# Hybrid attention and convolution block on 8 cores: six places for w_out, four of its loads without the wait for the convolution's last store, half of the scaling on VectorE, gates without the wait for g1

**Profiler page.** The page is one execution under the profiler, slowest core; times in us unless marked ns, Lnnn a source line. Parts: engine busy times, 40 slices in busy tenths (PEclk is TensorE's granted clock), DMA queues, the critical chain, the costliest instruction groups (busy, mean ns, idle before and its releaser), DMA issues.

```text
span 2295.4 us, 42855 instructions; the slowest of 8 cores (2285.5 to 2295.4 us)
## 1 busy us (share of the span) xinstructions
PE 2209.8 (96%) x13324; PEld 1278.0 (56%) x13324; DVE 1483.6 (65%) x2090; ACT 1054.0 (46%) x1871; POOL 830.9 (36%) x913
## 2 busy tenths in 40 slices
PE   4999999999998999998999999999999999999998
PEld 3555555555554888884666666644444444444443
DVE  5654256777767788875666666687566675555564
ACT  2652255656553333342455555468788871111111
POOL 0011287757532577755111111100000123445443
PEclk9999999999999999999999999999999999999999
DMA  9978547478865667576555554565656555444442
GB/s 260 263 231 237 158 136 205 129 183 216 220 164 156 204 133 164 123 236 208 177 184 184 184 184 148 184 208 163 172 133 153 184 173 210 183 169 183 166 165 111
DMA packets 128020, 415.53 MB, mean 181 GB/s; under 512 B 11316, under 2 KB 61620, under 8 KB 107448
## 3 DMA queue, kind: packets, MB, share of 16 engines
q1 hardware_dynamic: 104904, 319.45, 42.2%
q0 software_dynamic: 21168, 90.19, 17.4%
q10 hardware_dynamic: 1728, 3.15, 0.4%
HBM read 314.17 MB, written 155.19 MB: 204 GB/s over the span
## 4 chain that ended last, share of the span: by engine, by line
PE 85%; DMA 6%; DVE 4%; issue 3%; POOL 1%; ACT 1%; DVEq 0%; SPq 0%; ACTq 0%; POOLq 0%
PE ps L511 18%; PE ps L631 17%; PE ps L605 16%; PE ps L380 12%; PE ps L253 5%; PE ps L525 4%; PE ps L564 4%; DMA big<-x 3%; PE ps L532 2%; PE ps L447 1%; DMA big<-hTd 1%; PE ps L406 1%; PE ps L421 1%; POOL big L1998 1%; PE ps L577 1%
## 5 line engine op out<-in xcount | busy, mean ns | idle before, releaser
L511 PE MATMUL ps<-big 128*128 128x256 bf16 x4144 | 464.7, 273 | 12.9 <-DVE big L1142 10.0
L511 PEld LDWEIGHTS ps<-big 128*128 128x128 bf16 x4144 | 403.1, 98 | 74.2 <-issue 21.4
L605 PE MATMUL ps<-big 128*128 128x512 bf16 x1792 | 388.4, 379 | 3.3 <-DVE big L1574 1.5
L631 PE MATMUL ps<-big 128*128 128x512 bf16 x1792 | 387.3, 379 | 2.0 <-DVE big L1617 1.1
L380 PE MATMUL ps<-big 128*128 128x512 bf16 x1536 | 361.7, 380 | 0.0
L605 PEld LDWEIGHTS ps<-big 128*128 128x128 bf16 x1792 | 174.6, 98 | 216.0 <-issue 7.3
L631 PEld LDWEIGHTS ps<-big 128*128 128x128 bf16 x1792 | 175.2, 98 | 213.9 <-issue 2.9
L380 PEld LDWEIGHTS ps<-big 128*128 128x128 bf16 x1536 | 143.2, 98 | 144.8 <-issue 3.2
L2011 POOL TENSOR_TENSOR big<-big 128x512 bf16<-128x512 f32 x64 | 84.4, 1322 | 354.4 <-DVE big L1200 341.1
L1340 DVE TENSOR_TENSOR big<-ps,big 128x384 f32<-128x384 f32 (+1 forms) x192 | 121.2, 632 | 131.3 <-PE ps L408 130.9
L253 PE MATMUL ps<-big 128*128 128x512 bf16 x768 | 175.1, 385 | 8.1 <-DVE big L1300 5.0
(11 more groups left out here) (186 smaller groups left out, 3270.0 us busy)
## 6 DMA issues: line engine op xcount, KB each, us to landing
big<-x SPq DMA_DIRECT2D x64, 512.0 KB, 6.6
fd<-big SPq DMA_DIRECT2D x128, 256.0 KB, 3.0
big<-fd SPq DMA_DIRECT2D x32, 1024.0 KB, 7.0
big<-wsd SPq DMA_DIRECT2D x34, 896.0 KB, 8.2
big<-hsd SPq DMA_DIRECT2D x15, 1792.0 KB, 11.9
big<-w_ada SPq DMA_DIRECT2D x24, 1024.0 KB, 8.1
wsd<-big POOLq DMA_DIRECT2D x20, 1024.0 KB, 9.3
x1s<-big SPq DMA_DIRECT2D x32, 512.0 KB, 4.5
```

The lines of the kernel that those rows point to most:

```text
L511: mm = E.matmul(self.psf(b)[:, s * 256:(s + 1) * 256], lhsT=self.ws[tiles[s]][:, wi, k, :], rhs=h[:, hi, k, :], start=first and s == 0 and ...
L605: mm = E.matmul(self.psf(b), lhsT=self.w1t[q][:, wi, k, c * 128:(c + 1) * 128], rhs=h[hi][:, k, :], start=first and k == 0, stop=k == 3, s ...
L631: mm = E.matmul(self.psf(b), lhsT=rows[:, j, :], rhs=self.w2t[q][:, c, wi, :], start=first and j == 0, stop=j == 15, skip_group_check=True)
```

**Timings so far.**

| what | value |
|---|---|
| time, median of 3 runs | 2298.27 us (2298.15 to 2299.71) |
| time of the profiled execution | 2296.93 us |
| its span, slowest core | 2295.4 us |
| TensorE busy | 2209.8 us, 96% |
| VectorE, ScalarE, GpSimd busy | 65%, 46%, 36% |
| DMA from 1030 to 1040 us of the span | engines 100% busy, 326 GB/s |
| `dve_wo`, four combinations | from 1069.72: 1.21, 2.10, 1.23 and 1.23 us, to 1075.80 |

**Task.**

```python
h = rmsnorm(x, g_norm_mix) * (1.0 + scale1) + shift1
q, k, v, cb, cc, cx, g_a, g_b = split(h @ w_in)
y_attn = merged_dilated_attention(q, k, v) @ w_branch_attn
y_conv = (cb * causal_short_conv(cc * cx, conv_w)) @ w_branch_conv
merged = sigmoid(g_a + ba) * y_attn + sigmoid(g_b + bb) * y_conv
x = x + gate1 * (merged @ w_out)
h2 = rmsnorm(x, g_norm_mlp) * (1.0 + scale2) + shift2
x = x + gate2 * (square(relu(h2 @ w_mlp_in)) @ w_mlp_out)
return rmsnorm(x, g_norm_final)
```

**Modification.**

`w_out`'s eight pieces get six places (pieces 6 and 7 use those of 4 and 5 again); pieces 0, 1, 4 and 5 are loaded without the wait for `yd`. GpSimd scales pieces 0 to 3, VectorE 4 to 7 (`wo_scale`), and the four combinations are spread over VectorE's branches 5, 6 and 7. GpSimd's gates no longer stand behind a wait for g1, which moves into `wo_scale`. The load of h for tile 1 (`sp_h7(E, 1, 3)`) moves behind the w_out loads. The out products wait for the pieces and combinations they use, in steps.

```diff
--- before.py
+++ after.py
@@ -165,7 +165,7 @@
         self.h2s = bf16(64, 8 * 512).rearrange('p (k t) -> p k t', k=8)
         self.junk = bf16(72, D)
         self.g1b = [f32(130, 512), f32(74, 512)]
-        self.wof = [f32(k, D) for k in (180, 184, 196, 200)]
+        self.wof = [f32(k, D) for k in (196, 200, 180, 184, 64, 68, 64, 68)]
         self.xt = [f32(k, D) for k in (180, 184, 196, 200)]
         self.xn = [bf16(k, 2 * D).rearrange('p (h n) -> p h n', h=2)[:, :, 0:512] for k in (180, 184, 196, 200)]
 
@@ -438,7 +438,7 @@
 
         c, m = divmod(n, 3)
         if m == 0 and c == 0:
-            E.wait_ge(self.sem('hc'), 16)
+            E.wait_ge(self.sem('hTd'), 32)
         if m == 0 and c % 4 == 0:
             E.wait_ge(self.sem('wp%d' % (c // 4)), 96)
         w = self.wp[c // 4][(c % 4 // 2) * 3 + (1, 2, 0)[m]]
@@ -547,8 +547,10 @@
         h = (b11, b21, self.mt[3], self.mt[0], self.mt[1], self.mt[2], b22)[wi]
         if n == 0:
             if t == 0:
-                E.wait_ge(self.sem('wos'), 20)
+                E.wait_ge(self.sem('wos'), 8)
             E.wait_ge(self.sem('mrg'), 8 * (t + 1) if t < 7 else 62)
+        if t == 0 and n in (2, 4):
+            E.wait_ge(self.sem('wod'), 4 + 2 * n)
         if n % 2 == 0 and name == 'P5':
             E.wait_ge(self.sem('mt'), 4 * t + 1)
         if n == 4 and t == 7:
@@ -639,7 +641,7 @@
 
 
         E.wait_ge(sem('small'), 80)
-        E.activation(out=self.c_sig, in_=self.c_sb, func=AF.Sigmoid).then_inc(sem('csig'), 1)
+        E.activation(out=self.c_sig, in_=self.c_sb, func=AF.Sigmoid).then_inc(sem('cact'), 1)
         for i in range(4):
             self.act_row(E, i)
         self.act_hT(E, 0)
@@ -973,12 +975,12 @@
         E.tensor_copy(out=self.idb, in_=self.id32).then_inc(sem('consts'), 1)
         E.memset(self.onesb, 1.0).then_inc(sem('consts'), 1)
         E.memset(self.ones32, 1.0).then_inc(sem('consts'), 1)
-        E.wait_ge(sem('csig'), 1)
+        E.wait_ge(sem('cact'), 1)
         E.tensor_tensor(out=self.cact, in0=self.c_sb, in1=self.c_sig, op=ALU.mult).then_inc(sem('cact'), 1)
         for i in range(4):
             self.dve_var(E, i)
             self.dve_row(E, i)
-        E.wait_ge(sem('cact'), 1)
+        E.wait_ge(sem('cact'), 2)
         for cg in range(4):
             self.dve_ada_sums(E, cg)
         b = self.wait_full(E, 'modc')
@@ -1054,6 +1056,9 @@
                         self.dve_branch(E, t, f)
                         if i == 2 and t:
                             self.dve_flip(E, t - 1, 2 * f - 3)
+                    if t == 0 and i == 2:
+                        self.wo_scale(E, 4, 'wod')
+                        self.wo_scale(E, 5, 'wod')
                 if i == 1 and t:
                     self.dve_rstd2(E, t - 1)
                     E.wait_ge(sem('rstd2'), t)
@@ -1063,14 +1068,17 @@
             self.dve_c12(E, q + 3)
             for f in range(5, 8):
                 self.dve_branch(E, t, f)
+                if t == 0:
+                    if f == 5:
+                        self.wo_scale(E, 6, 'wod')
+                        self.wo_scale(E, 7, 'wod')
+                    for m in ((0,), (1,), (2, 3))[f - 5]:
+                        self.dve_wo(E, m)
                 if f == 6:
                     self.dve_mrg_sum(E, t, 0)
                 elif f == 5 and t == 7:
                     for m in range(3):
                         self.dve_w1(E, 0, m)
-            if t == 0:
-                for m in range(4):
-                    self.dve_wo(E, m)
 
 
         for n in range(14):
@@ -1394,12 +1402,28 @@
             E.wait_ge(sem('tap2'), c + 1)
             E.tensor_tensor(out=self.yT[:, c, :], in0=self.psf(b), in1=u, op=ALU.mult).then_inc(self.free[b], 1)
 
+    def wo_scale(self, E, k, done):
+
+
+        a11, a12, a22, s1 = self.wo[:4]
+        lo, hi = ((a11, s1), (a12, a22))[k // 4]
+        E.wait_ge(self.sem('g1b'), 32)
+        if k < 4:
+            E.wait_ge(self.sem('xt%d' % ((k + 2) % 4)), 144)
+        else:
+            E.wait_ge(self.sem('wof'), 32 if k < 6 else 64)
+        for half, w in enumerate((lo, hi)):
+            E.tensor_tensor(out=w[:, k % 4, :], in0=self.wof[k][:, half * 512:half * 512 + 512], in1=self.g1b[half],
+                            op=ALU.mult).then_inc(self.sem(done), 1)
+
     def dve_wo(self, E, i):
 
 
         a11, a12, a22, s1, s2, s3, s4 = self.wo
-        done = self.sem('wos')
-        E.wait_ge(done, 16 + i)
+        done = self.sem('wod')
+        E.wait_ge(done, 8 + i)
+        if i == 0:
+            E.wait_ge(self.sem('wos'), 8)
         if i == 0:
             E.tensor_tensor(out=s3, in0=a11, in1=s1, op=ALU.subtract).then_inc(done, 1)
         elif i == 1:
@@ -1418,7 +1442,8 @@
         if i == 0:
             E.wait_ge(self.sem('mrg'), 8 * t + 6)
             if t == 0:
-                E.wait_ge(self.sem('wos'), 16)
+                E.wait_ge(self.sem('wos'), 8)
+                E.wait_ge(self.sem('wod'), 8)
             E.tensor_tensor(out=t1, in0=b12, in1=b11, op=ALU.subtract).then_inc(done, 1)
         elif i == 1:
             E.wait_ge(self.sem('mrg'), 8 * t + 8)
@@ -1436,9 +1461,9 @@
         name, _, i, row, half = self.out_of(t, n)
         if n % 2 == 0 and name in ('P1', 'P6'):
             for r in (row, row + 1):
-                E.wait_ge(self.sem('xt%d' % r), 160 + 16 * (t + 1))
+                E.wait_ge(self.sem('xt%d' % r), 144 + 16 * (t + 1))
         if name == 'P5' and t == 7:
-            E.wait_ge(self.sem('xt%d' % row), 160 + 16 * (t + 1))
+            E.wait_ge(self.sem('xt%d' % row), 144 + 16 * (t + 1))
         b = self.wait_full(E, ('o', t, name, i))
         for other in {'P2': ('P1',), 'P7': ('P5',), 'P3': ('P6',)}.get(name, ()):
             self.wait_free(E, ('o', t, other, i))
@@ -1724,12 +1749,11 @@
                 self.pool_w1_cast(E, (q - 10) // 3)
         self.pool_mix(E, NQ - 1)
         E.wait_ge(sem('y'), 56)
-        E.wait_ge(sem('g1b'), 32)
         for t in range(8):
             for f in range(8):
                 if t == 0 and f in (2, 4):
-                    for k in range(2 * f - 4, 2 * f):
-                        self.pool_wo(E, k)
+                    for k in (f - 2, f - 1):
+                        self.wo_scale(E, k, 'wos')
                 if t == 7 and f in (2, 4):
                     self.wait_full(E, ('P3', 'q', NQ + 28 + f // 2))
                     self.pool_w1(E, f // 2 - 1)
@@ -1988,16 +2012,6 @@
                         op1=ALU.add).then_inc(sem('tap0'), 1)
         E.tensor_copy(out=cr, in_=z[:, 512:514]).then_inc(sem('carry'), 1)
 
-    def pool_wo(self, E, k):
-
-
-        a11, a12, a22, s1 = self.wo[:4]
-        lo, hi = ((a11, s1), (a12, a22))[k // 4]
-        E.wait_ge(self.sem('xt%d' % (k % 4)), 128 + 16 * (k // 4 + 1))
-        for half, w in enumerate((lo, hi)):
-            E.tensor_tensor(out=w[:, k % 4, :], in0=self.wof[k % 4][:, half * 512:half * 512 + 512], in1=self.g1b[half],
-                            op=ALU.mult).then_inc(self.sem('wos'), 1)
-
     def pool_gate(self, E, t, f):
         i, e = divmod(f, 2)
         r = self.ring_of(NQ + 4 * t + i)
@@ -2072,7 +2086,7 @@
         self.wait_full(E, ('qk', 11, 7))
         E.wait_ge(sem('hb'), 256)
         E.wait_ge(sem('hTd'), 16)
-        E.dma_start(out=self.hc, in_=io['hTd']).then_inc(sem('hc'), 16)
+        E.dma_start(out=self.hc, in_=io['hTd']).then_inc(sem('hTd'), 16)
         for w in (4, 8):
             self.sp_ws(E, w)
         self.wait_full(E, ('qk', 11, 15))
@@ -2124,13 +2138,14 @@
                 E.wait_ge(sem('od'), 64)
                 self.sp_oT(E, 0)
                 self.sp_ws(E, 15)
-                self.sp_h7(E, 1, 3)
             E.wait_ge(sem('y'), 8 * t)
             E.dma_start(out=io['yd'][t], in_=self.yT).then_inc(sem('yd'), 16)
         E.wait_ge(sem('gst0'), 32)
         E.wait_ge(sem('gst1'), 32)
         for half in range(2):
             E.dma_start(out=self.g1b[half], in_=io['gbd'][0][:, half * 512:half * 512 + 512]).then_inc(sem('g1b'), 16)
+        for k in (0, 1):
+            self.sp_wo(E, k)
 
 
         for t in range(8):
@@ -2140,9 +2155,12 @@
             for w in ((18, 19), (16, 17))[t % 2]:
                 self.sp_ws(E, w)
             if t == 0:
+                for k in (4, 5):
+                    self.sp_wo(E, k)
                 E.wait_ge(sem('yd'), 128)
-                for k in range(8):
+                for k in (2, 3, 6, 7):
                     self.sp_wo(E, k)
+                self.sp_h7(E, 1, 3)
             else:
                 self.wait_full(E, ('h2', t - 1, 3))
             self.sp_x(E, t)
@@ -2261,16 +2279,17 @@
     def sp_wo(self, E, k):
 
 
-        if k >= 4:
-            E.wait_ge(self.sem('wos'), 2 * (k - 4) + 2)
-        E.dma_start(out=self.wof[k % 4], in_=self.io['w_out'][:, k, :]).then_inc(self.sem('xt%d' % (k % 4)), 16)
+        if k >= 6:
+            E.wait_ge(self.sem('wod'), 2 * k - 10)
```

(4 more changed lines are left out.)

**Estimate beforehand.** TensorE, 96% busy, was taken to bound the kernel. Waits saved, 0.7 + 5.7 + 4.5 us, less a new 3 us wait, gave 7.9 us; less 1 us for slower VectorE work, the forecast was 2291.4 us, range 2287.8 to 2296.5.

**Effect.** The kernel needs nearly the same time, 0.36% less.

| | before | after |
|---|---|---|
| time, median of 6 runs | 2298.06 us (2295.63 to 2299.71) | 2291.44 us |
| runs in the ratio | the same six | 2295.23, 2287.34, 2287.65, 2287.54 us |
| ratio | | 0.9964, 95% interval 0.9947 to 0.9982 |
| profiled execution: time, and span of its slowest core | 2296.93 us, 2295.4 us | 2295.23 us, 2293.7 us |
| stage, median (mean) of 8 cores | 66.6 us (66.4) | 57.9 us (58.5) |

In two of the six runs after, 2433.13 and 2706.50 us, one die's cores had a granted clock of 0.92 to 0.93 and of 0.81 to 0.82, with the other die at 0.99 and more; such runs, here and in the experiments, are in the medians of all runs and not in the ratios. The ratio is a gain of 8.3 us, interval 4.1 to 12.2.

The account below looks back on a forecast made before the run.

Parts of the forecast that it names:

- The time: Whole kernel: 2291.4 us, range 2287.8 to 2296.5; chance 0.77 of faster by over 0.2%, 0.18 within 0.2%, 0.05 slower.
- The 5.7 us wait: Start of the merge stage: TensorE's 5.7 us wait for VectorE's eviction at L1142 goes, with gates 2 and 3 earlier.
- The 0.7 us wait for weights: Start of the merge stage: TensorE's 0.7 us idle for weights goes, counted in full as gain.
- The sum: Merge stage: 0.7 + 5.7 + 4.5 - 3 = 7.9 us of TensorE's waits saved, before 1 us is taken off.
- The 1792 KB of h: Load queue: moving the 1.79 MB load of h7 behind the loads that matter frees 5.5 us at 326 GB/s.
- A wait of about 3 us for the last gate: Before the out products: TensorE waits about 3 us for the last gate, in place of 4.5 us for w_out's last combination.
- 1 us taken off for slower VectorE work beside GpSimd: Merge stage: VectorE works slower while GpSimd runs, so 1 us is taken off the 7.9 us gain.
- Gates without the wait for g1: GpSimd's first gates: gates 0 and 1 run without g1, listed among the changes that help; no size of its own.
- The gain stays: Behind the change: TensorE has hardly any idle time left afterwards, so the gain should stay.
- The way to a slower kernel: Next tile's h, needed at about 1060 us, lands at 1072 if the loads slip: 2303 us; slower had chance 0.05.

**Why the prediction was right, and which steps of it missed.**

The main cause of the gain is the order of the loads. Four of the eight w_out pieces went ahead of the wait for the convolution's last store, and the 1792 KB load of the next tile's h went behind the w_out loads. So GpSimd finished sooner the gates (its sums of two branches) that free the buffers VectorE needs, and TensorE's wait of 4.5 to 6.8 us for VectorE's eviction went, with the half-clock restart behind it. Measured from the first branch product to the product behind the out products, the stage took 66.6 us before and 57.9 after. The loads alone brought it to 61.9 us, the split of the scaling between GpSimd and VectorE alone to 64.4 us. With the split in place the loads were worth 6.6 us (64.4 to 57.9), without it 4.7; the split was worth 4.0 with the loads (61.9 to 57.9) and 2.2 without.

The two moves of loads act at different places. With all w_out loads late again, TensorE waited 1.6 to 4.9 us for the evictions and the stage took 61.5 us. With h ahead again, no core waited for them, but the wait for the fourth quad's weights grew to between 1.3 and 5.6 us and the stage took 63.3 us.

- The time: 2291.4 us was forecast and 2291.44 measured, but the closeness is luck. The measured figure is the middle between two runs, of 2287.65 and 2295.23 us, and no run came within 3 us of it. The forecast was a gain of 6.9 us; the ratio of the runs gives 8.3 (4.1 to 12.2), the stage 7.9 by the mean and 8.7 by the median of the cores. The agreement is one of size and direction.
- The 5.7 us wait goes, since gates 2 and 3 are done by about 1042 instead of 1054.5: right. On a core that entered the stage at the same time in both kernels, gate 2 came 13.5 us earlier, and the wait for the eviction fell from 6.8 to 0 us (0.2 to 0.4 us for the eviction of a branch stood in its place on six of the eight cores). The parts were as reasoned: the first pieces were scaled 11.2 us earlier and 4.9 us less scaling stood ahead, and of these 16.1 us GpSimd then spent 2.5 waiting for the branch that the gate needs.
- The 0.7 us wait for weights goes: wrong, this step failed. It grew from 0.4 to 1.1 us in the mean of the cores, up to 2.7 us. Behind the two longest, 2.2 and 2.7 us, the 56 matmuls that follow took 7.94 us instead of 6.28, at a granted clock of 0.50. The sum had credited h's 1792 KB leaving the queue and had not debited the 1024 KB of w_out that now stand ahead of those weights. With all w_out loads late again the wait was zero on every core, though the stage was 3.6 us longer, as VectorE then waited for its pieces. By bytes alone the wait should still have shrunk, since more left than came. But h had been issued about 7 us before the convolution's last store, and the two w_out pieces are issued behind it, directly ahead of the weights. That this makes the difference is argued and not shown.
- The 1792 KB of h are 5.5 us of queue: right that its place matters, but not shown as a sum. With h back ahead the stage was 5.4 us longer by the median of the cores and 3.8 by the mean, of which 2.4 us are the longer wait for the weights; behind a 5.58 us wait the granted clock was again 0.50, and the next 56 matmuls took 8.62 us instead of 6.28. That the median comes near 5.5 us is chance, since part of it is clock.
- A wait of about 3 us for the last gate takes the place of the 4.5 us wait for a combination: right, it was 2.9 to 3.5 us on every core. VectorE's own queue makes it: four scalings at 3.56 us (0.9 us each in the mean, not the 0.7 estimated) and two combinations ahead of its last branches. For these two the prediction took 2.4 us, though the first two in its table are 1.21 and 2.10 us; they took 1.22 and 1.21. With the combinations last the wait was gone, 1.3 to 2.4 us came back inside the out products, and the stage was 1.9 us shorter. The prediction saw the two combinations ahead of the last gate and took the spread as part of the gain all the same. It costs.
- 1 us taken off for slower VectorE work beside GpSimd: the work was slower. On the core with matching timelines the eight scalings took 7.1 us, where 5.5 were estimated. But the wait for the last gate, in which it would show, was 3.1 us where 3 had been taken without it. So the term was not needed beside that wait, and it stands by chance for idle time that the sum lacked.
- Gates without the wait for g1: it was listed with the gains and is worth nothing that can be seen. With the wait put back the stage was 57.4 against 57.9 us.
- The term that was missing is the clock. The sum was 6.9 us of idle time and nothing else; idle time in the stage fell by 6.0 us in the mean, the stage by 7.9. Behind the old 6.8 us wait TensorE's granted clock was 0.50 and its next 16 matmuls took 2.0 us longer than at full clock. The prediction priced the wait alone. This gain left out and the missed wait for weights have opposite signs, and they partly hid each other. Nor is the clock's price gone: behind the new wait of 3.1 us ahead of the out products the granted clock was 0.50 again, and they took 13.8 us, where 12.1 is the estimate for full clock.
- The gain stays: right. Behind the stage every core took 1205.4 us before and 1205.7 to 1206.1 us after; 0.4 us were lost there, in every kernel in which VectorE scales and not with the loads alone; no run settles where.
- The way to a slower kernel, that h lands late: it did not. TensorE waited 0.7 us at most for it.

What stays open: the time ahead of the stage varies by 7 to 8 us between the cores of one run, in the kernel before as in the one after. So only the stage, and not the whole time, tells effects of 2 us apart. And four of the kernels rest on one profiled execution each and on no ratio of times: h ahead again, all loads late, combinations last, wait for g1 back.

**What to carry to other kernels.**

When a helper engine's work stands between a load and the engine that bounds the kernel, price the place in the queue first, with every byte that moves ahead of something as well as what moves back. Split the helper's work only once its data are there: with late data the second engine just takes the wait into its own stream. And count a wait in a stream of matmuls with the slow restart behind it: here the matmuls behind waits of 2.2 to 6.8 us took 1.4 to 2.5 us longer on the cores where the granted clock had fallen. With the combinations last, two waits of 2.0 and 1.1 us inside the out products had no such restart on one core, where the one of 3.1 us ahead of them had.

**What the runs showed of the hardware that was not expected.**

VectorE's multiplication of two f32 tiles in SBUF (128x512 to bf16) took 0.68 us at its fastest and up to 1.76 us beside GpSimd's operations on SBUF. With only the split and the old order of loads, all eight scalings of one core (L1416; minimum, median, maximum in ns):

```profile
L1416 DVE TENSOR_TENSOR big<-big x8: 677/1600/1756, 1040.3 to 1058.6; 128x512 bf16<-128x512 f32 x8
```

GpSimd's scalings went from 1.27 us to 1.71 us at most on that core. In the kernel before, the last gate took 2.12 us instead of 1.26 beside VectorE's combinations, which have two bf16 inputs of 128x2048, and one of these took 2.10 us instead of 1.21. VectorE's evictions, with one operand in PSUM, stayed at 0.68 to 0.69 us throughout. The Trainium skill says in "SBUF — State Buffer", section "Who interferes with whom", that a VectorE instruction with two SBUF inputs contends with a GpSimd instruction that reads SBUF. By that rule, the trace agrees: the slow ones are those with two SBUF inputs. The split therefore more than doubled VectorE's price just where both engines work on SBUF at the same time. In the kernel after they overlap only in part, and the four took 3.58 us.
